# Second-attention queries projected three tiles ahead, with moved staging buffers, loads and norm sums

## What was changed

Tiles 3 and 4 of attention B's first queries leave the stretch ahead of it; from then on a unit's filler projects the query tile three units on, for 17 of the 20 units instead of 15. Two of the four `vst` buffers move off the memory of `kn`; the first write to the second set of `qn` waits for two stores of four. The weights of attention B load after the first head pair of attention A, one weight of the merge later. The sum for norm 1 on tile 4 and its scaling come later among the `vn` projections. Norm 2 on tile 0 is summed by eight matmuls instead of on GpSimd. In the feed-forwards some scalings of the next norm come ahead of the evictions of the down projection instead of behind them.

```diff
-ADDED = [(1, 0), (1, 1), (1, 2)] + [(2, t) for t in range(5)] + [(3, t) for t in range(4)]
+ADDED = [(1, 0), (1, 1), (1, 2)] + [(2, t) for t in range(1, 5)] + [(3, t) for t in range(4)]
...
-            if sq and dc in (0, 2):
-                squares(*sq, range(2 * dc, 2 * dc + 4))
+            at0 = 0 if sq in ADDED else 2
+            if sq and dc in (at0, at0 + 2):
+                squares(*sq, range(2 * (dc - at0), 2 * (dc - at0) + 4))
...
+                if nm and len(nm) == 3:
+                    scale(*nm[:2], range(nm[2] + q, nm[2] + q + 1))
                 n = len(todo) // 4
                 for i, (g1, t1, dc) in enumerate(todo[n * q:n * q + n]):
                     down(ph, g1, t1, dc)
...
-                elif nm and len(nm) == 3:
-                    scale(*nm[:2], range(nm[2] + q, nm[2] + q + 1))
...
         if t == 1:
             squares(1, 4)
-            norm(1, 4)
         for b in range(4):
             proj("vn", 0, 4 * t + b)
-            if t == 0 and b == 1:
-                norm(1, 3)
-            if t < 2 and b >= 2:
-                scale(1, 3 + t, range(4 * b - 8, 4 * b - 4))
+            if t < 2 and b == 1:
+                norm(1, 3 + t)
+            if t == 0 and b >= 2:
+                scale(1, 3, range(4 * b - 8, 4 * b - 4))
+            if t == 2 and b < 2:
+                scale(1, 4, range(4 * b, 4 * b + 4))
...
             for t in range(NT):
-                fillers([("ks", 0, t), ("qs", 0, t)])
+                fillers([("ks", 0, t), ("qs", 0, t)] if t < 3 else [("ks", 0, t)])
+            ahead = [("qs", c, t) for c in range(4) for t in range(NT)][3:]
...
-                    elif s.c < 3:
-                        fillers([("qs", s.c + 1, s.t)])
+                    elif ahead:
+                        fillers([ahead.pop(0)])
...
-        vst = [put(f"vst{i}", [128, 512], F32, R0 + 56320 + 2048 * i) for i in range(4)]
+        vst = [put(f"vst{i}", [128, 512], F32, R0 + (56320, 58368, 20480, 22528)[i]) for i in range(4)]
...
                     if n == 0:
-                        e.wait_ge(d_spill[4], 16)
+                        for d in d_spill:
+                            e.wait_ge(d, 16)
...
-                        if i == 1 and t == 0:
-                            for d in d_st:
+                        if i in (1, 2) and t == 0:
+                            for d in d_st[2 * i - 2:2 * i]:
                                 e.wait_ge(d, 16)
...
                 bias_load(1)
-                e.dma_start(out=w_qs[:].rearrange("p k n -> p (k n)"), in_=wq_sw).then_inc(d_wsk, 16)
-                e.dma_start(out=w_ks[:].rearrange("p k n -> p (k n)"), in_=wk_sw).then_inc(d_wqn, 16)
-                e.dma_start(out=w_vs[:].rearrange("p k n -> p (k n)"), in_=wv_sw).then_inc(d_wvs, 16)
                 qk_load(2)
...
                         if s.c == 0:
                             qk_load(3)
+                            e.dma_start(out=w_qs[:].rearrange("p k n -> p (k n)"), in_=wq_sw).then_inc(d_wsk, 16)
+                            e.dma_start(out=w_ks[:].rearrange("p k n -> p (k n)"), in_=wk_sw).then_inc(d_wqn, 16)
+                            e.dma_start(out=w_vs[:].rearrange("p k n -> p (k n)"), in_=wv_sw).then_inc(d_wvs, 16)
...
-                    if s.br == 1 and s.t == 4 and s.c == 2:
+                    if s.br == 1 and s.t == 1 and s.c == 3:
+
                         mg_load(1)
```

## The computation

```python
x = x + 0.5 * gt1 * swiglu(modulate(x, norm_ffn1, sh1, sc1), f1_gate, f1_up, f1_down)
h = modulate(x, norm_mix, shm, scm)                       # rmsnorm(x, g) * (1 + scale) + shift
qa, ka, va, qb, kb, vb, gates = split(h @ w_in)
# attention A: 8 heads, 2-D neighbourhood with a bias, plus cached context keys
# attention B: 8 query heads on 2 key heads, rotary, a band of 128 keys to either side, plus cached context keys
y = (sigmoid(g_na) * (y_na @ w_branch_na) + sigmoid(g_swa) * (y_swa @ w_branch_swa)) @ w_out
x = x + gtm * y
x = x + 0.5 * gt2 * swiglu(modulate(x, norm_ffn2, sh2, sc2), f2_gate, f2_up, f2_down)
return rmsnorm(x, norm_final)
# outputs too: keys and values of A and B for the context tokens
```

## Baseline

| | |
|---|---|
| time, median of 3 (lowest to highest) | 1928.7 us (1926.91 to 1929.9) |
| the profiled execution's own time | 1928.22 us |
| its span, slowest core (all cores) | 1926.7 us (1917.5 to 1926.7) |
| busy: TensorE (PE) | 1801.0 us, 93% |
| busy: VectorE (DVE), ScalarE (ACT), GpSimd (POOL) | 1207.9, 642.4, 253.2 us |
| PE's share of the chain that ended last | 81% |

### Profiler output for the unedited kernel

The page is one execution under the profiler, slowest core; times in us unless marked ns, Lnnn a source line. Parts: engine busy times, 40 slices in busy tenths (PEclk is TensorE's granted clock), DMA queues, the critical chain, the costliest instruction groups (busy, mean ns, idle before and its releaser), DMA issues.

```text
span 1926.7 us, 30956 instructions; the slowest of 8 cores (1917.5 to 1926.7 us)
## 1 busy us (share of the span) xinstructions
PE 1801.0 (93%) x10116; PEld 816.7 (42%) x10116; DVE 1207.9 (63%) x1710; ACT 642.4 (33%) x943; POOL 253.2 (13%) x256
## 2 busy tenths in 40 slices
PE   2899999999999898998887999999999999999996
PEld 1344444444444343444333444444444444444442
DVE  1387666666667835666775443456776666666689
ACT  2562111111114645774777222235521111111144
POOL 1000000000003200115442000033200000000033
PEclk9899999999999999999998999999999999999998
DMA  9943324333112554242211411071021111111114
GB/s 185 226 93 55 70 41 74 59 55 55 34 34 88 137 113 84 54 87 59 75 56 42 95 19 32 17 197 44 1 55 34 21 25 34 34 34 34 34 45 175
DMA packets 21784, 130.28 MB, mean 68 GB/s; under 512 B 2560, under 2 KB 3968, under 8 KB 12672
## 3 DMA queue, kind: packets, MB, share of 16 engines
q0 software_dynamic: 12672, 74.63, 22.6%
q1 hardware_dynamic: 8960, 53.68, 7.8%
HBM read 178.67 MB, written 23.59 MB: 105 GB/s over the span
## 4 chain that ended last, share of the span: by engine, by line
PE 81%; DVE 5%; issue 5%; DMA 4%; ACT 4%; POOL 1%; another core or an unknown queue 0%; DVEq 0%; ACTq 0%; POOLq 0%; SPq 0%
PE ps L604 37%; PE ps L557 20%; PE ps L620 18%; DMA wslot<-f1w 3%; PE ps L751 2%; PE ps L709 2%; DVE tmpn L1041 1%; ACT sqb L878 1%; DVE xT L979 1%; DMA nv_na<-vst 1%; DVE tmpn L956 1%; PE ps L590 1%; DVE xT L950 1%; PE ps L574 0%; ACT L831 0%
## 5 line engine op out<-in xcount | busy, mean ns | idle before, releaser
L604 PE MATMUL ps<-hT,wslot 128*128 128x512 bf16 x3520 | 840.0, 382 | 15.2 <-DMA wslot<-f1w 7.9
L979 DVE SCALAR_TENSOR_TENSOR xT<-ps,scal,xT 128x512 f32<-128x512 f32 x880 | 619.0, 744 | 196.6 <-PE ps L620 196.0
L604 PEld LDWEIGHTS ps<-hT,wslot 128*128 128x128 bf16 x3520 | 346.0, 98 | 440.0 <-issue 30.8
L620 PE MATMUL ps<-actb,wslot 128*128 128x512 bf16 x1760 | 456.1, 380 | 10.8 <-DVE actb L968 4.2
L849 ACT ACTIVATE sgb<-ps 128x512 f32<-128x512 f32 x220 | 130.9, 595 | 798.7 <-PE ps L604 798.5
L620 PEld LDWEIGHTS ps<-actb,wslot 128*128 128x128 bf16 x1760 | 168.9, 98 | 224.0 <-issue 28.5
L968 DVE TENSOR_TENSOR actb<-ps,sgb 128x512 bf16<-128x512 f32 x220 | 151.8, 690 | 160.4 <-PE ps L604 156.7
L557 PE MATMUL ps<-hT,w_g 128*128 128x512 bf16 x640 | 145.4, 380 | 0.0
L1062 DVE TENSOR_TENSOR tmpn<-ps,tmpn 128x512 f32<-128x512 f32 x80 | 55.3, 692 | 121.6 <-PE ps L557 121.6
L875 ACT ACTIVATE sqb<-tmpn 128x1024 bf16<-128x1024 f32 (+4 forms) x104 | 96.7, 948 | 76.5 <-DVE tmpn L1041 58.8
L839 ACT ACTIVATE hT<-tmpn,scal 128x512 bf16<-128x512 f32 x120 | 83.7, 718 | 90.3 <-DVE tmpn L956 89.9
(11 more groups left out here) (102 smaller groups left out, 1206.0 us busy)
## 6 DMA issues: line engine op xcount, KB each, us to landing
adas<-w_ada POOLq DMA_DIRECT2D x17, 1024.0 KB, 11.4
wslot<-f1w POOLq DMA_DIRECT2D x11, 1024.0 KB, 9.4
wslot<-f2w POOLq DMA_DIRECT2D x11, 1024.0 KB, 8.1
xT<-x_fm SPq DMA_DIRECT2D x5, 2048.0 KB, 17.5
scrX<-xT SPq DMA_DIRECT2D x5, 2048.0 KB, 7.2
xT<-scrX SPq DMA_DIRECT2D x5, 2048.0 KB, 13.3
csT<-c_cs SPq DMA_DIRECT2D x16, 512.0 KB, 3.8
y_fm<-xT SPq DMA_DIRECT2D x8, 1024.0 KB, 3.9
```

Source lines behind the costliest of these rows:

```text
L604: mm = e.matmul(banks[u.b], wv[:, c, j * 128:(j + 1) * 128], hT[:, c, tsl(t)], start=(c == 0), stop=(c == 7))
L620: mm = e.matmul(banks[u.b], wdv[:, j, dc * 128:(dc + 1) * 128], actb[k % 3][:, j, :], start=(j == 0), stop=(j == G - 1))
L979: e.scalar_tensor_tensor(xT[:, HOME[t], dc, :], banks[u.b], scal[:, ph, 2, dc, kind(t):kind(t) + 1], xT[:, HOME[t], dc, :], ALU.mult, ALU. ...
```

## Forecast, written ahead of the run

TensorE, busy 93% of the span and carrying 81% of the chain that ended last, was taken as the bound; 5 + 3.5 + 1 + 2.5 + 1.5 = 13.5 us off 1928.7 gave 1915 us, range 1908 to 1924.

## On the chip

The edit saved 0.8% of the run time.

| | before | after |
|---|---|---|
| time, median (lowest to highest), same chip | 1929.08 us (1926.91 to 1929.9) | 1912.98 us (1912.92 to 1914.09) |
| ratio, 95% interval | | 0.992 (0.9902 to 0.9937) |
| span of the profiled execution, slowest core | 1926.7 us | 1911.4 us |
| TensorE busy | 1801.0 us | 1796.7 us |

The kernel is 0.8% faster, about 16 us. TensorE's busy time fell by 4.3 us, though it does seven matmuls more; the larger part of the gain is waits.

The account below looks back on a forecast made before the run.

Parts of the forecast that it names:

- The stores at the start of attention A: Start of attention A: VectorE's 9.69 us wait for four value stores shortens; 5 us of about 8 counted as gained.
- a later bias load: Start of attention A: the bias load starts about 3 us later, because the scaling it waits for moves back.
- all three terms: Start of attention A: only two stores waited for, 1.5 MB of loads moved away, bias load about 3 us later.
- Norm 1 on tile 4: Norm 1's sum on tile 4: squares no earlier, but two projections (3.5 us) go ahead; 3.5 us gained.
- The second feed-forward's start: Second feed-forward: TensorE's 2.67 us wait for GpSimd's sums ends, for seven more matmuls of 0.2 us; about 1 us gained.
- The scalings ahead of the evictions: Feed-forwards: scalings ahead of the evictions shorten the 7.0 us of waits for the normed input; 2.5 us gained.
- Attention B: Attention B: about 2.5 us gained ahead of it, about 1 us given back in its units; 1.5 us in the sum.
- The first half: Ahead of attention B: rotary wait of 5.4 us; one rotary and two projections less give about 2.5 us.
- The second half: Attention B's units: two more units with a filler take about 1 us back, running at the exponentials' pace.
- The forecast's way to the other side: Attention B: rotary work ahead of masks, 20 units at 0.7 us more, first two stores still late; about 1934 us.

## Afterwards

### Why the prediction was right, and where its steps were wrong

The forecast was 13.5 us off, 1915 us; measured were 16 us off, 1912.98. The gain is not one cause but five small ones and one loss, each read by putting that part alone back: by the ratios the late weight loads are worth 5.4 us (0.9948 against 0.992 of 1930), the scalings ahead of the evictions 4.4, the new fillers 4.1, the sum of norm 1 on tile 4 1.9 and the split wait for the stores 1.4, and norm 2's eight matmuls cost 2.3. That adds up to 14.9 of 15.4 us, but partly by luck: the parts lean on each other, each of these differences has an interval of 3 us or more, and the same runs read by stages give about 19 us (5.7, 5.7, 5.0, 2.2, 2.0 and a loss of 1.5). The smallest three stand on the stages alone. The forecast's sum was near in part by luck too: the 2.5 us that it had wrong at the second feed-forward were made up by the scalings and attention B, which gave more than it counted. The largest single cause is the 1.5 MB of attention B's weights that leave the stretch in which the value stores must land: with them early again attention A took 158.0 us instead of 152.2.

1. *The stores at the start of attention A: 5 us gained, of about 8, from two stores being waited for instead of four and from 1.5 MB of loads moved away, less a later bias load.* Right, 4.8 us, and all three terms are there, though the forecast gave none of them a price of its own. Waiting for all four stores again cost 2.0 us (154.2 against 152.2), the loads put back early 5.7 (158.0 against 152.2), and with norm 1's sum, and so the bias load, back in its old place attention A took 150.3 us, 6.8 less than in the kernel before, so the move of the sum cost 1.9. What set the landing is how much of the loads was left when the stores were issued: the same 256 KB took 19.6 us with the weights early and 12.6 with them late where the stores were issued 15.7 us behind the first load, and 13.2 (weights early, the kernel before) and 6.5 (weights late) where they were issued 22.4 and 22.6 us behind it. The Trainium skill, on the page "DMA: Bandwidth & Descriptors", section "Queues, rings and completion order", states that each DMA engine takes turns between the queues that have work, a packet at a time. The packets here are of 5.8 KB on average on GpSimd's queue and 1.8 KB on the stores' (4.18 and 1.31 MB in 720 each), so by that page, if the profile's packets are the page's, the stores would get about a quarter of the bytes while the loads last, an estimate, and the trace agrees in kind: the last load landed at 742.8 us before the change and at 731.1 after it, and VectorE's wait for the stores ended at 742.98 and 731.43.

2. *Norm 1 on tile 4: 3.5 us, from two projections going ahead of a sum that is no earlier.* Right: the value projections got 4.0 us shorter. What it triggers the forecast charged to the stores, as a later bias load. With that sum alone put back the value projections gave 4.1 us back and attention A gained 1.9, since the stores then came 7 us later behind the loads and VectorE no longer waited for them. The net worth of moving the sum is about 2 us.

3. *The second feed-forward's start: about 1 us gained. Wrong in sign, 1.5 us lost.* The forecast took it that TensorE's wait of 2.67 us for GpSimd's sum of tile 1 ends when GpSimd no longer has tile 0's to make. But in the kernel before GpSimd had been idle for 16.77 us when it started tile 1's. It waits for ScalarE's squares, and these stand in ScalarE's order behind tile 0's table load, logarithm and exponential, which wait for tile 0's sum on TensorE; GpSimd's own seven adds then take another 10.6 us. Taking tile 0's adds from GpSimd shortens nothing there; the wait stayed at 2.67 us and the eight matmuls for one (1.89 for 0.38 us) are pure cost. With tile 0 back on GpSimd the stretch from the first output projection matmul to the second feed-forward fell from 46.4 to 44.8 us, as in the kernel before. The step that failed: a wait was laid to the engine named in it, without the row of that engine that says what it waited for itself. A 2.67 us wait that was counted as gone stayed, and 1.5 us of matmuls were added.

4. *The scalings ahead of the evictions: 2.5 us.* Right mechanism, too small: 1.2 us by 200 us, 2.8 at the end of the first feed-forward and 1.7 in the second, 5.7 in sum of the stages when they were put back (4.4 by the ratio). The forecast counted the wait for the normed input, which did fall by 2.5 us (7.0 to 4.5), and not the waits for evictions at the end of the feed-forward, where the scalings had stood at the end of VectorE's queue.

5. *Attention B: 2.5 us gained ahead of it, 1 us given back.* The first half was right (2.1 us; 1.9 when undone), though not by a shorter wait: on the slowest core the total wait for the rotary grew from 5.4 to 7.6 us, as two projections that had filled it went away, and the first value matmul came earlier all the same. The second half was wrong: 17 units with a filler instead of 15 cost nothing, 121.3 us for 121.7 over four head pairs that no fall of the clock had made longer. TensorE is not what paces the units: a projection of 1.9 us fits into its waits for the masks and exponentials. Apart from that, falls of the granted clock make single head pairs 1.5 us longer on some cores (a mean of 0.94 or 0.95 in such a pair, for 0.96 to 1.00). With the old fillers put back the units took 3.1 us more, of which 0.4 is the units' own pace. The rest goes with these falls: on the two cores that had none in the first three head pairs the units took 127.4 and 127.7 us, on the five such cores after the change 126.0 to 127.9, and on the others of the run with the old fillers up to 131.4. Over all traces 14 of 48 pairs had one with the old fillers, 21 of 144 with the new. Why the new order should have fewer stays open.

The forecast's way to the other side, the rotary's VectorE work ahead of the masks making each unit 0.7 us longer, did not come about: the units' stage was 1.0 us shorter.

### What to carry to other kernels

A small store beside a queue of large loads landed here only when those loads were nearly through; look at what is queued ahead of it, and at how long before it. Moving loads that are needed late gave 5.7 us here, splitting the wait 2.0, and issuing the store 7 us sooner behind the loads took 1.9 back. A wait names the engine that came last, not its cause: follow that engine's own row one step back before pricing a change that takes work off it. Where one change has many small parts, the starts of a few instructions, read on all cores, tell 1 us of 1900, where the time itself doesn't.

### What the runs showed of the hardware that was not expected

Store time grew with what was still queued ahead, not with what was stored: 256 KB in 6.5, 12.6, 13.2 and 19.6 us within the same 60 us of the program. And TensorE's granted clock fell within attention B on one core and not on another of the same run (0.71 and 1.00 in the same 5 us), behind like waits (0.54, 0.28 and 0.68 us on the first, 0.48, 0.28 and 0.68 on the second), and made a projection of 1.89 us one of 3.55.
